# A decoder trunk's first output product without loops, with tile loads issued a tile earlier, and its first units and tail in another order

**Profiler page.** The page is one execution under the profiler, slowest core; times in us unless marked ns, Lnnn a source line. Parts: engine busy times, 40 slices in busy tenths (PEclk is TensorE's granted clock), DMA queues, the critical chain, the costliest instruction groups (busy, mean ns, idle before and its releaser), DMA issues.

```text
span 2580.3 us, 39983 instructions
## 1 busy us (share of the span) xinstructions
PE 2468.9 (96%) x14168; PEld 2259.7 (88%) x14168; DVE 1532.0 (59%) x2946; ACT 1170.2 (45%) x2671; POOL 894.1 (35%) x824
## 2 busy tenths in 40 slices
PE   6999999999999879999999999999999999899997
PEld 5999999999987667777999999998888899788885
DVE  7999778867734333211454554434665665788884
ACT  5777776766655432100101001003665566666662
POOL 4667566644322201111222222323222222243333
PEclk9999999999999989999999999999999999899999
DMA  5354544444555453872445455456686565544541
GB/s 196 132 177 141 202 166 148 152 164 166 188 176 169 156 169 125 255 215 105 113 101 125 115 112 128 102 142 206 227 285 231 181 206 189 182 144 161 174 144 66
DMA packets 274344, 421.60 MB, mean 163 GB/s; under 512 B 78072, under 2 KB 192528, under 8 KB 267008
## 3 DMA queue, kind: packets, MB, share of 16 engines
q1 hardware_dynamic: 270048, 375.48, 47.1%
q10 hardware_dynamic: 4128, 44.00, 5.2%
HBM read 299.76 MB, written 163.68 MB: 180 GB/s over the span
## 4 chain that ended last, share of the span: by engine, by line
PE 57%; DMA 2%; DVE 2%; ACT 1%; SPq 1%; issue 1%; POOL 0%; ACTq 0%; DVEq 0%; POOLq 0%
PE p_pair L2381 13%; PE p_pair L1662 7%; PE p_pair L1663 7%; PE p_pair L1664 7%; PE p_pair L1626 4%; PE p_pair L1628 4%; PE p_pair L1627 4%; PE p_pair L2371 3%; PE p_tps L2351 2%; PE g_score L2343 1%; PE g_score L2344 1%; PE g_score L2342 1%; PE p_pair L2373 1%; DMA g_kv_raw<-scratch_kv_rows 1%; PE p_tps L2463 1%
## 5 line engine op out<-in xcount | busy, mean ns | idle before, releaser
L531 PE MATMUL a_pair<-a_t_hi,a_w_hi 128*128 128x342 f32 (+1 forms) x1288 | 415.7, 323 | 18.0 <-issue 11.6
L533 PE MATMUL a_pair<-a_t_hi,a_w_lo 128*128 128x342 f32 (+1 forms) x1288 | 415.2, 322 | 0.0
L532 PE MATMUL a_pair<-a_t_lo,a_w_hi 128*128 128x342 f32 (+1 forms) x1288 | 414.4, 322 | 0.0
L1662 PE MATMUL p_pair<-p_ht_hi,p_q_hi 128*128 128x416 f32 (+1 forms) x960 | 335.9, 350 | 0.4 <-DVE p_turned L1796 0.4
L1663 PE MATMUL p_pair<-p_ht_lo,p_q_hi 128*128 128x416 f32 (+1 forms) x960 | 335.7, 350 | 0.0
L1664 PE MATMUL p_pair<-p_ht_hi,p_q_lo 128*128 128x416 f32 (+1 forms) x960 | 334.4, 348 | 0.0
L1855 POOL TENSOR_TENSOR p_q_out<-p_q_out,p_turned 128x416 f32<-128x416 f32 (+1 forms) x120 | 142.1, 1199 | 397.3 <-DVE p_turned L1796 327.4
L531 PEld LDWEIGHTS a_pair<-a_t_hi,a_w_hi 128*128 128x128 f32 x1288 | 245.9, 191 | 21.5 <-issue 21.0
L1794 DVE TENSOR_TENSOR p_q_out<-p_pair,p_table 128x416 f32<-128x416 f32 (+1 forms) x120 | 93.0, 775 | 284.9 <-PE p_pair L1664 147.6
L532 PEld LDWEIGHTS a_pair<-a_t_lo,a_w_hi 128*128 128x128 f32 x1288 | 245.4, 190 | 0.0
L533 PEld LDWEIGHTS a_pair<-a_t_hi,a_w_lo 128*128 128x128 f32 x1288 | 245.0, 190 | 0.0
(11 more groups left out here) (256 smaller groups left out, 6134.7 us busy)
## 6 DMA issues: line engine op xcount, KB each, us to landing
a_w_raw<-a_w_in SPq DMA_DIRECT2D x48, 1024.0 KB, 4.9
out_cache_kv_g_sample<-cache_kv_g ACTq DMA_DIRECT2D x40, 684.0 KB, 4.5
p_table<-rope_columns SPq DMA_DIRECT2D x60, 416.0 KB, 3.2
scratch_q_tiles<-p_q_out SPq DMA_DIRECT2D x48, 512.0 KB, 5.7
g_q_raw<-scratch_q_tiles SPq DMA_DIRECT2D x48, 512.0 KB, 4.8
scratch_partial<-g_parts SPq DMA_DIRECT2D x32, 520.0 KB, 5.3
g_parts<-scratch_partial SPq DMA_DIRECT2D x32, 520.0 KB, 4.9
g_rows_hi<-scratch_ht_tiles SPq DMA_DIRECT2D x29, 512.0 KB, 5.8
```

Source lines behind the costliest of these rows:

```text
L531: nc.tensor.matmul(out, hi[:, k, :], th, start=k == 0, stop=False)
L532: nc.tensor.matmul(out, hi[:, k, :], tl, start=False, stop=False)
L533: last = nc.tensor.matmul(out, lo[:, k, :], th, start=False, stop=k == KH - 1)
L1662: nc.tensor.matmul(out, hi, ht_hi[:, k, cols], start=(k == 0), stop=False)
```

**Timings so far.**

- median of 3 runs: 2580.22 us (2577.77 to 2580.47)
- profiled execution, its time: 2582.08 us
- its span in the trace: 2580.3 us
- mean granted clock of TensorE: 0.983
- TensorE busy: 2468.9 us (96%)
- VectorE, ScalarE, GpSimd busy: 1532.0, 1170.2, 894.1 us (59, 45, 35%)
- phase a / phase b on TensorE, from its first matmul: 14.4 / 698.4 us
- last matmul of phase b starts, first matmul of p starts: 897.2, 914.7 us

**Task.**

```python
# layer 0: gated short convolution; layer 1: dilated window attention with shared keys and values
h = rms_norm(x, g_pre)
b_gate, c_gate, u_in, z = jnp.split(h @ w_in, 4, axis=-1)
u = c_gate * u_in
y = b_gate * causal_short_conv(concatenate([past, u]), w_conv, T)
out = (y * silu(z)) @ w_out                  # the first output product
x = x + rms_norm(out, g_post)
# shared_kv(x), b_queries(x), three groups (window, dilation) = (128,1), (512,4), (2048,16)
o = sum over groups of alpha_g * attention_g
x = x + rms_norm((o * silu(z)) @ b_w_out, b_norm_post)
```

**Modification.** In phase b the loops of all five engines are written out (17 tiles in a row), and the load of a tile's columns of y is issued one tile earlier, ahead of the stores. In the first units ScalarE, not VectorE, squares the third and fourth quarter of the tokens, and some of its splits stand in another order. `dip`, by which fewer weights are split ahead around the end of a pass, holds only around the first of the two pass boundaries. In the tail, `final(IN_LOOP - 1)` comes behind the next job's first half and low parts, the last job's Newton rounds run on VectorE, and its last product and store are cut into two halves.

```diff
         def dip(n, j):
             u = n % UNITS
-            return 2 * (n > 0 and (u == UNITS - 1 and n < TOTAL - 1 and j > 0 or u == 0))
+            return 2 * (n == UNITS - 1 and j > 0 or n == UNITS)
...
             def add_squares(p, c):
                 pool.wait_ge(s_sq, 4 * p + c + 1)
-                if p == 0 and c == 3:
-                    pool.wait_ge(s_t[2], 2)
...
             def square_tokens(p, c):          # ScalarE
                 kh, k2 = divmod(c, 2)
                 act.wait_ge(s_x[c], 16 * (p + 1))
+                if p == 0:
+                    if c == 3:
+                        act.wait_ge(s_total, 1)
+                    dst = t1[:].rearrange("p k n -> p (k n)").rearrange("p (a n) -> p a n", a=2) if c == 2 else squared
+                    nc.scalar.activation(dst[:] if c == 3 else dst, x[:, kh, 2 * k2:2 * k2 + 2, :],
+                                         ACT.Square).then_inc(s_sq, 1)
+                    return
...
             weight_hi(1)
+            square_tokens(0, 2)
+            scale(2)
+            square_tokens(0, 3)
+            scale(3)
+            for k in range(2):
+                token_hi(0, 2, k)
             weight_hi(2)
             for k in range(2):
-                scale(2 + k)
-                token_hi(0, 2, k)
+                token_hi(0, 6, k)
             weight_hi(3)
-            for k in range(2):
-                token_hi(0, 6, k)
...
             weight_lo(0)                      # VectorE
             for k in range(2):
                 token_lo(0, "b12", k)
-            square_tokens(2)
             weight_lo(1)
-            square_tokens(3)
...
-        with sp.Fori(0, LOOPS) as i:          # loads and stores of phase b
-            for u in range(2):
-                load_y(2 * i + u + 2, u)
-                load_x(2 * i + u + 2, u)
-                store(2 * i + u, u)
-        load_y(NT, 0)
-        load_x(NT, 0)
-        for t in TAIL:
+        load_y(2, 0)
+        for t in range(NT + 1):
+            if t + 3 <= NT:
+                load_y(t + 3, (t + 3) % 2)
+            if t + 2 <= NT:
+                load_x(t + 2, t % 2)
             store(t, t % 2)
...
-        product(0, 0)                         # TensorE; ACT, DVE and POOL likewise
-        product(1, 1)
-        with pe.Fori(1, LOOPS) as i:
-            for u in range(2):
-                product(2 * i + u, u)
-        for t in TAIL:
+        for t in range(NT + 1):
             product(t, t % 2)
...
         def store_y(j):                       # second output product
+            if j == OUT_JOBS - 1:
+                for half in range(2):
+                    cols = slice(half * BANK, (half + 1) * BANK)
+                    sp.wait_ge(s_y, j + 1 + half)
+                    sp.dma_start(y_prompt[t * P:(t + 1) * P, cols], h_buf[b][:, cols]).then_inc(s_ystore[b], 16)
+                return
...
         gated(NT)
-        final(IN_LOOP - 1)
         for j in range(IN_LOOP, OUT_JOBS):
             times_gain(j, 0)
             if j + 1 < OUT_JOBS:
                 for x in range(2):
                     gated_lo(j + 1, x)
+            if j == IN_LOOP:
+                final(IN_LOOP - 1)
             times_gain(j, 1)
             rstd_guess(j)
-            final(j)
+            if j + 1 < OUT_JOBS:
+                final(j)
+        newton_steps(dve, nc.vector, OUT_JOBS - 1)
+        for half in range(2):
+            last_half(half)
```

More of the change, by code:

```diff
@@ L751, in square_tokens @@
                 dve.wait_ge(s_x[c], 16)
-                if c == 3:
-                    dve.wait_ge(s_total, 1)
                 src = x[:, kh, 2 * k2:2 * k2 + 2, :]
-                third = t1[:].rearrange("p k n -> p (k n)").rearrange("p (a n) -> p a n", a=2)
-                dst = (scales[0][:], squared[:], third, squared[:])[c]
+                dst = (scales[0][:], squared[:])[c]
                 nc.vector.tensor_tensor(dst, src, src, ALU.mult).then_inc(s_sq, 1)
@@ L2308, in loads_and_stores @@
         for b in range(2):
-            sp.wait_ge(s_ystore[b], 16 * len(range(b, OUT_JOBS, 2)))
+            sp.wait_ge(s_ystore[b], 16 * (len(range(b, OUT_JOBS, 2)) + (b == (OUT_JOBS - 1) % 2)))
     def products(pe):
@@ L2715, in weights_lo, with newton_steps @@
             nc.vector.tensor_tensor(dst, w_raw[n % RAW][:], high, ALU.subtract).then_inc(s_wlo, 1)
+    def newton_steps(engine, unit, j):
+        n = out_height(j)
+        mean, r, e = scratch[0:n, 0:1], stat[0:n, 2:3], scratch[0:n, 1:2]
+        engine.wait_ge(s_guess, 3 * j + 3)
+        for x in range(3):
+            steps = 12 * j + 4 * x
+            if steps > 0:
+                engine.wait_ge(s_newton, steps)
+            unit.tensor_tensor(e, r, r, ALU.mult).then_inc(s_newton, 1)
+            engine.wait_ge(s_newton, steps + 1)
+            unit.tensor_tensor(e, e, mean, ALU.mult).then_inc(s_newton, 1)
+            engine.wait_ge(s_newton, steps + 2)
+            unit.tensor_scalar(e, e, -0.5, 1.5, ALU.mult, ALU.add).then_inc(s_newton, 1)
+            engine.wait_ge(s_newton, steps + 3)
+            unit.tensor_tensor(r, r, e, ALU.mult).then_inc(s_newton, 1)
     def sums_and_lows(dve):
@@ L2865, in final, with last_half @@
                                            in1=h_buf[b][0:n, :], op0=ALU.mult, op1=ALU.add).then_inc(s_y, 1)
+        def last_half(half):
+            j = OUT_JOBS - 1
+            b, cols = j % 2, slice(half * BANK, (half + 1) * BANK)
+            if half == 0:
+                dve.wait_ge(s_h[b], 16 * (j // 2 + 1))
+                dve.wait_ge(s_newton, 12 * j + 12)
+                dve.wait_ge(s_copy, 2 * j + 2)
+            nc.vector.scalar_tensor_tensor(out=h_buf[b][:, cols], in0=out_sb[b][:, cols], scalar=stat[:, 2:3],
+                                           in1=h_buf[b][:, cols], op0=ALU.mult, op1=ALU.add).then_inc(s_y, 1)
         def sample_queries_of(x):
@@ L3025, in weigh_first @@
               .then_inc(s_weigh, 1)
[L3027 to L3042, removed]
         pool.wait_ge(s_qrot, q_jobs)
@@ L3064, in low_parts @@
             if i == 1 and out_job(a - 1) is not None:
-                rstd(out_job(a - 1))
+                newton_steps(pool, nc.gpsimd, out_job(a - 1))
             if c in queries_in:
@@ L3070, in low_parts @@
         weigh_first(NT - 1)
-        for j in range(IN_LOOP - 1, OUT_JOBS):
-            rstd(j)
+        for j in range(IN_LOOP - 1, OUT_JOBS - 1):
+            newton_steps(pool, nc.gpsimd, j)
     return Attention(load_weights, load_first, loads_and_stores, products, weights_hi, exponentials_and_highs,
```

**Predicted.** The prediction took TensorE (96% busy) as the bound and summed savings in its waits: output product 9.3, start 2.9, second boundary 2.5, tail 5.4, together 20.1 us, so 2560 us, range 2551 to 2570.

**Outcome.** New time over old: 0.9914, so faster.

| | before | after |
|---|---|---|
| median | 2580.34 us (2577.77 to 2587.26, 4 runs) | 2558.93 us (2555.05 to 2564.14, 4 runs) |
| ratio | | 0.9914, 95% interval 0.9886 to 0.9942 |
| profiled execution, its time / span | 2582.08 / 2580.3 us | 2564.14 / 2562.4 us |
| third unit's first matmul | 58.42 | 54.48 |
| from the last gap of the first boundary to phase b | 435.7 | 432.3 |

The account below looks back on a forecast made before the run.

Parts of the forecast that it names:

- the start: First units: with squares on ScalarE, GpSimd's adds end earlier; first wait grows about 1 us, second shrinks; 2.9 us gained.
- the tail: End of kernel: 4.05 us wait for the sample's low rows shrinks, 3.9 us; last steps on VectorE with halved store, 1.5 us.
- the output product: Phase b: loading y a tile earlier removes TensorE's waits for y's low half, 10.8 us in all; 9.3 us counted.
- the second pass boundary: Between second and third pass: two more weights split ahead shorten gaps of 1.92 and 3.95 us; 2.5 us counted.
- The step that failed: Phase b: y's load goes out a tile earlier, 11 us against a longest wait of 4.8 us, so these waits go.
- a tile's chain takes about 10 us: Phase b: the chain from square to store behind a tile's product stays under the product's 11.1 us, so TensorE stays bound.
- The other side: Unlooped code must be fetched, half-microsecond waits per tile on four engines, VectorE late at second boundary: 2582 us; slower given 0.02.

**Why the prediction was right in its sum and wrong in two of its four terms.**

Forecast 2560 us, measured 2558.93. The sum was added up from four places where TensorE waited. Two of them, the start and the tail, hold with their mechanisms. The two others, the output product (the largest) and the second pass boundary, came out in size by other causes than the ones given: there the agreement is luck.

**The main cause.** Of the 21.4 us about 10 come from phase b (10.1 in the two traces), and there from ScalarE's table loads. The hardware loop's body held two of them, 1.28 us each, for every two tiles: the loop begins with a square and goes on to a square root, and loads for both in every pass. ScalarE goes through its list in order, from a tile's square over the root, the wait for the sum on GpSimd and the second root to the normalised rows. Without table loads that takes 10.0 us a tile with y loaded late (10.9 less 0.93 of waiting for the product, with ScalarE's loop alone written out) and 10.8 with y loaded early (in the kernel after the squares of two successive tiles start at 793.25 and 804.06 us). TensorE's product of a tile takes 10.9, not the 11.1 that I had from the whole stage. With the loads two tiles took 23.7 us in the kernel before, and 24.4, 2 x 10.8 + 2.8, in the run with the loops kept and y loaded early, against 2 x 10.9 = 21.9 for the products: ScalarE's chain, not TensorE, was the bound. With ScalarE's loop alone written out the kernel took 2569.97 us against 2579.9, and phase b to the projections 205.6 us in place of 216.3. With y early, all loops kept and one load of the two taken out, a pass of two tiles fell from 24.4 to 23.2 us.

**The step that failed: "the load goes out a tile earlier, so these waits should go".** TensorE waited 10.8 us for the low half of y, which waited for the high half, which waited 46.3 us for the load; I read the last link as the cause. With the loops written out and the load left late, ScalarE still waited 47.1 us for y and TensorE only 2.6. With the load early and the loops kept, ScalarE waited 4.5 us for y, TensorE 8.6 us, and its wait for the projections' first rows grew from 17.1 to 21.1: 2585.5 us, no gain. The reason lies in ScalarE's list, where the wait for y stands just ahead of the wait for GpSimd's sum. In the kernel before it waited 46.3 us for y and 30.6 for the sum, 76.9 together; with y early 77.2 for the sum alone. Time saved at the load was waited at the sum.

The early load is worth nothing that these traces can show: with ScalarE's loop written out, phase b to the projections takes 205.6 us with it late, and in the changed kernel, with it early, 206.2. It has a small price, for GpSimd's sum then runs beside VectorE's subtraction for y and takes 3.1 us on average in the kernel after, against 2.4 with the load late and ScalarE's loop written out.

Beside it failed the sentence that a tile's chain takes about 10 us and leaves TensorE the bound: 10.0 is what it takes without table loads, which were left out though they stood in the timeline. The 9.3 us that I counted, 10.1 in the trace, came out because I had counted nearly the whole of TensorE's waits in phase b, and the change takes the true cause out along with the supposed one. Of the 10.8 us of waits 2.6 stood before the first tile and stayed, so I had also counted more waits than an earlier load could reach.

**Start, forecast 2.9 us, measured 3.9 at the third unit.** (It is 4.5 from TensorE's first matmul, which came 0.6 us later in the profiled execution of the kernel after.) The mechanism, the squares moved from VectorE to ScalarE so that GpSimd's adds end earlier, holds. The subtraction of two token parts took VectorE 5.44 us before, beside GpSimd's adds; now GpSimd is done with its sums of squares at 25.5 us, and the same pair takes 1.65 us from 27.53. The wait of 4.15 us is gone and with it the next of 1.24, which I had not counted; the first wait grew from 1.6 to 1.9, and to 2.4 and 2.75 in two further runs of the same order, where I had said about 1 us more. The Trainium skill, "GPSIMD Engine Reference", section "1. Specifications", says that GpSimd's SBUF interfaces are shared with VectorE, with contention where VectorE's instruction has two SBUF inputs; the trace agrees, with 5.44 against 1.65 us. Which of the two engines loses is not the same each time: the next pair of subtractions (at 32.84 in the kernel after) keeps its 1.65 us, and GpSimd's pair of adds beside it takes 6.09; in the kernel before the two took 4.62 and 4.52.

**Second boundary, forecast 2.5 us, measured 2.5, by another cause.** The stretch from the first boundary to phase b took 434.6 us on average in the six of the eight measured kernels that split two weights fewer ahead at the second boundary, and 432.2 in the two that do not (3.4 us apart in the one pair of profiles); with that old rule alone put back into the changed kernel the gaps of 1.92 and 3.96 us return. I had counted the 2.5 us as waiting that goes. But VectorE has the same work there, as I had said myself, and the two gaps become five waits for evacuations, 5.3 us in place of 5.9: 0.6 us. The other 2 us are the clock, which I left out. Behind the two gaps TensorE was granted 0.62 to 0.82 of its clock for 8 us, behind the five, none of them over 2 us, 1.00. That the clock made up for the waits that stayed is luck.

**Tail, forecast 5.4 us, measured 6.2.** The wait of 4.05 us became 0.43, and the end behind the last product's second half (its start to the end of the span) went from 10.0 to 8.7 us. These are 3.6 and 1.4 us. The rest, 1.2 us, is the clock, which I left out here too: behind the idle time TensorE was granted 0.56 of full speed over the next 3 us, so 1.3 us of work, and 1.00 in the kernel after.

**The other side, forecast as waits of half a microsecond for code that is no longer looped, did not come.** The half microsecond was a guess that no row gave. In phase b of the kernel after TensorE waits for nothing after its first tile.

**The profiled execution shows 17.9 us and not 21.4**, since between the projections and the sample's product it took 1631.4 us and the profiled one of before 1626.2. No code differs there in any of the eight kernels, whose traces give 1625.3 to 1631.4 us, and the lowest is that of the changed kernel with the old lookahead rule: scatter between executions, as far as eight traces tell, and not a cost of the change. Without phase b's part the kernel took 2567.66 us, so the parts add up within their intervals: 13.5 us for that, with 9.9 for ScalarE's loop alone 23.4, with 7.8 for all five loops written out 21.2, against 21.4 measured together.

**What to carry to other kernels.**

Before a chain of waits is blamed on its last link, ask what each engine's own list takes per tile, with everything that stands in it, and compare it with the engine that should be the bound; a wait that lies inside the slack of that list is no cause. A hardware loop on ScalarE that mixes functions should be looked at for table loads in its body: writing out that one loop gave all that writing out five gave. Two candidate causes in one change are told apart cheaply by doing each alone; here one gave everything and the other nothing. A gap on TensorE should be priced with the matmuls behind it: at the second boundary nearly all the gaps' length stayed, and the clock behind them gave the gain.

**What the runs showed of the hardware.**

A table load costs what its row says and little more: in the run with y loaded ahead and both loads in a pass, two tiles took 24.4 us, 2.8 above twice 10.8, so 1.4 us a load with its row at 1.28; taking one out and adding a root of one element won 1.14 us. Seven passes of the loop held 14 loads with the square at their head, 7 with a root at their head, and the 17 tiles without the loop held one. The Trainium skill, "ScalarE: Activation LUTs", section "What ACT_TABLE_LOAD costs", gives 1283 ns for the load, which the rows bear out, and another 1380 ns of drain for every switch, 2.66 us in all; here ScalarE starts the load 0.02 us after an activation's end and the next activation 0.02 us after the load, and the measurement decides.

VectorE and GpSimd slow each other. GpSimd's sum of 128 x 1024 took 2.4 us with nothing beside it and 3.3 beside a subtraction of VectorE's, which kept its 1.2 us; in the first units a pair of VectorE's subtractions took 5.44 us beside GpSimd's adds and 1.65 without.

After an idle time of 4.05 us TensorE's granted clock was 0.56 for 3 us, in the main the 1.2 GHz level, and its matmuls took 0.63 us where they take 0.39 at full clock; after 0.43 us it stayed at 1.00 (2.4 GHz). After gaps of 1.92 and 3.95 us it was 0.62 to 0.82 for 8 us in six kernels, and after five gaps of 0.43 to 1.97 us it stayed at 1.00 in two.
